# Six V-row gathers of the first block moved in among its U-row gathers

**Profile.** The page is one execution under the profiler, slowest core; times in us unless marked ns, Lnnn a source line. Parts: engine busy times, 40 slices in busy tenths (PEclk is TensorE's granted clock), DMA queues, the critical chain, the costliest instruction groups (busy, mean ns, idle before and its releaser), DMA issues.

```text
span 3426.8 us, 44703 instructions
## 1 busy us (share of the span) xinstructions
PE 2366.0 (69%) x15137; PEld 1299.2 (38%) x15137; DVE 2307.4 (67%) x5581; ACT 905.0 (26%) x2550; POOL 2281.4 (67%) x2091
## 2 busy tenths in 40 slices
PE   7777646976847767768668867668757863344477
PEld 6556523654324345444244345444224420000011
DVE  3538888777787777767877777768786676444400
ACT  3423212332213223323124222324123311111122
POOL 1003875666767777776777777677777777777675
PEclk9989767988968879879778879879868875555555
DMA  5466898999999999999999999999999999999999
GB/s 158 135 237 203 305 348 309 397 381 377 354 336 395 408 388 413 409 407 404 394 366 400 408 392 413 408 406 407 407 363 401 408 398 352 400 409 409 409 402 370
DMA packets 401554, 1258.29 MB, mean 367 GB/s; under 512 B 43629, under 2 KB 107186, under 8 KB 394930
## 3 DMA queue, kind: packets, MB, share of 16 engines
q0 software_dynamic: 294912, 1073.87, 80.8%
q1 hardware_dynamic: 87986, 139.62, 11.4%
q10 hardware_dynamic: 18432, 41.95, 3.3%
HBM read 1232.18 MB, written 37.78 MB: 371 GB/s over the span
## 4 chain that ended last, share of the span: by engine, by line
POOL 24%; DMA 21%; PE 20%; DVE 20%; issue 9%; ACT 3%; DVEq 2%; ACTq 1%; SPq 0%; POOLq 0%
POOL u_ring L735 12%; PE zz L1616 12%; POOL v_ring L752 11%; DMA v_ring<-in_peer_v,idxT 9%; DMA u_ring<-in_peer_u,idx 8%; DVE u_ring L1170 6%; PE va L1616 3%; DMA u_ring<-in_peer_v,idxT 2%; PE rr L1616 2%; PE ox L1616 2%; POOL u_ring L752 1%; PE rr L1620 1%; DVE work L1503 1%; DVE work L1227 1%; DVE work L1446 1%
## 5 line engine op out<-in xcount | busy, mean ns | idle before, releaser
L735 POOL DMA_INDIRECT u_ring<-in_peer_u,idx x1024 | 1176.9, 1149 | 723.8 <-DVE work L1510 283.9
L752 POOL DMA_INDIRECT v_ring<-in_peer_v,idxT x960 | 1035.5, 1079 | 377.5 <-issue 235.7
L1170 DVE SCALAR_TENSOR_TENSOR u_ring<-u_ring,hn_t 128x1024 f32<-128x1024 f32 x896 | 1066.1, 1222 | 195.0 <-DMA u_ring<-in_peer_u,idx 190.8
L1616 PE MATMUL va<-v_ring,column 128*32 128x256 f32 x7680 | 769.4, 503 | 604.0 <-DMA v_ring<-in_peer_v,idxT 547.5
L1616 PE MATMUL zz<-work 128*128 128x256 f32 (+3 forms) x2880 | 649.6, 385 | 54.3 <-DVE work L1347 17.6
L1616 PEld LDWEIGHTS va<-v_ring,column 128*32 128x32 f32 x7680 | 196.9, 125 | 1143.1 <-DMA v_ring<-in_peer_v,idxT 902.0
L1616 PEld LDWEIGHTS zz<-work 128*128 128x128 f32 (+1 forms) x2880 | 477.6, 206 | 249.0 <-issue 139.6
L815 ACT ACTIVATE column<-onehot,wT 128x32 f32<-128x32 f32 x1024 | 284.8, 315 | 785.3 <-PE va L1616 749.6
L1170 DVE SCALAR_TENSOR_TENSOR u_ring<-u_ring,zz 128x1024 f32<-128x1024 f32 x128 | 156.2, 1221 | 170.0 <-DMA u_ring<-in_peer_u,idx 170.0
L1616 PE MATMUL rr<-work,later 128*128 128x512 f32 x144 | 97.3, 786 | 49.6 <-DVE work L1366 34.3
L1572 DVE TENSOR_TENSOR y_buf<-va,y_buf 128x1024 f32<-128x1024 f32 x8 | 9.8, 1220 | 171.8 <-PE va L1616 171.8
(11 more groups left out here) (314 smaller groups left out, 2745.5 us busy)
## 6 DMA issues: line engine op xcount, KB each, us to landing
work<-d_w SPq DMA_DIRECT2D x42, 1024.0 KB, 9.1
work<-in_w_out ACTq DMA_DIRECT2D x64, 512.0 KB, 9.7
u_ring<-in_peer_u,idx POOLq DMA_INDIRECT x1024, 11.8
v_ring<-in_peer_v,idxT POOLq DMA_INDIRECT x960
d_w<-in_w_in SPq DMA_DIRECT2D x14, 1024.0 KB, 12.9
work<-d_kT SPq DMA_DIRECT2D x36, 256.0 KB
work<-d_v SPq DMA_DIRECT2D x36, 256.0 KB, 6.7
w_q_t<-in_peer_w_q SPq DMA_DIRECT2D x1, 8192.0 KB, 25.6
```

The costliest lines, as they stand in the source:

```text
L735: g.indirect_dma_start(u_ring[:, n % RU, :], None, u_rows, bass.IndirectOffsetOnAxis(idx[b % 2][:, s:s + 1], 0)).then_inc(u_landed[n % RU] ...
L752: g.indirect_dma_start(v_row(n), None, v_rows, bass.IndirectOffsetOnAxis(idxT[b % 3][:, t:t + 1], 0)).then_inc(v_landed[slot] if slot < RV ...
L1170: v.scalar_tensor_tensor(u_ring[:, m % RU, :], u_ring[:, m % RU, :], 1.0, token, ALU.mult, ALU.mult, accum_out=dots[:, s:s + 1]).then_inc( ...
L1616: return t_.matmul(out_, lhsT, rhs, start=start, stop=stop, skip_group_check=True)
```

**Starting point.**

- median of 3 runs: 3422.51 us (3419.3 to 3431.98)
- the profiled execution's own time: 3428.76 us
- its span in the trace: 3426.8 us
- busy share of the span: PE 69%, VectorE 67%, GpSimd 67%, ScalarE 26%
- gathers (queue q0, software_dynamic): 1073.87 MB, 80.8% of the 16 DMA engines' span
- HBM over the span: 371 GB/s

**Computes.**

```python
def peer_ffn(hn, w_q, sub_keys_1, sub_keys_2, u_table, v_table):
    ...
    best, ci = lax.top_k(cand, PEER_TOPK)
    ...
    experts = e1 * N_KEYS + e2
    gates = jax.nn.softmax(best, axis=-1)
    ...
    def block(args):
        xb, eb, gb = args
        u = u_table[eb]
        act = jax.nn.gelu(jnp.einsum('thkd,td->thk', u, xb).astype(jnp.float32)) * gb
        vv = v_table[eb]
        return jnp.einsum('thk,thkd->td', act.astype(vv.dtype), vv)

def hybrid_layer(...):
    ...
    x = x + jnp.einsum('bsc,cd->bsd', mix, w_out)
    x = x + peer_ffn(rms_norm(x, norm2_w), peer_w_q, peer_sub_keys_1, peer_sub_keys_2, peer_u, peer_v)
```

**Patch.** Six entries of the list `ORDER` change place. V rows 0 to 5 of block 0 are taken out from behind U row 127 and put in one by one ahead of U rows 24, 32, 40, 48, 56 and 64. The first V row behind U row 127 is now V row 6. Nothing else changes: neither the buffers, nor the order in which VectorE and TensorE consume the rows, nor any computation.

```diff
-ORDER = list(issue_order())
+ORDER = [row for row in issue_order() if row not in [("v", n) for n in range(RV - 2)]]
+for _n in range(RV - 2):
+    ORDER.insert(ORDER.index(("u", 24 + 8 * _n)), ("v", _n))
```

**Forecast.** The prediction took block 0's U rows, issued by GpSimd, to bound the kernel where the change acts. Its terms summed as 3422.5 + 5 - 0.5, about 3427 us, with a range of 3416 to 3439 us.

**After the run.** Change in run time: +0.19%.

| | before | after |
|---|---|---|
| median of 22 runs | 3424.28 us (3412.26 to 3434.35) | 3430.91 us (3424.72 to 3439.55) |
| ratio to before, 95% interval | | 1.0019 (1.0011 to 1.0027) |
| span in the trace | 3426.8 us | 3433.6 us |

The ratio is 6.5 us of 3424.28 (3.8 to 9.2): a small loss that is clear of noise. From here on a result is given as the ratio and, behind it, the microseconds that it makes of the kernel before's median.

What follows compares the result with a forecast made beforehand.

Steps and rivals of the forecast that it cites:

- the end of the U rows sets the time: Block 0, 360 to 640 us: GpSimd's U-row issues are 36.3% of the chain of waits, their landing 10.7%; weights follow.
- six issues put the U rows back by 7.4 to 13.7 us: GpSimd, block 0: six V-row issues of 0.94 to 1.98 us, 0.30 us between issues, delay the U rows behind them.
- about half of this is absorbed: Block 0's U rows: full U ring or VectorE busy with the mixer absorbs about half, leaving some 5 us.
- hardly anything returns behind the U rows (0.5 us): Behind block 0's U rows: early V rows only lengthen TensorE's 10.90 us idle for ScalarE; 0.5 us subtracted in the sum.
- later blocks give nothing back: Later blocks: DMA is nine tenths busy or more and the same rows are left to gather.
- The strongest way to a slower end, 3441 us: Block 0: nothing absorbed, 13.7 us, last U row landing about 5 us later; chance of over 0.5% slower 0.09.
- The forecast sum: Whole kernel: 3422.5 us + 5 for the later U rows - 0.5 returned, about 3427 us.

**Why the prediction was right, and where its reasons were thinner than its number.**

The main cause of the loss: the six V-row gathers are issued by GpSimd, one after the other with the U rows of block 0, and every issue put ahead of U rows delays the last U row, the weights and all that follows. Six extra one-element gathers in the same places, which move hardly any bytes and leave the V rows where they were, made the kernel 5.5 us slower (ratio 1.0016, 1.0003 to 1.0029), twelve 9.9 us (1.0029, 1.0017 to 1.0042). Six loads of as many bytes, issued by ScalarE in the same stretch and read in table order, cost nothing (0.9988, 0.9978 to 0.9999). The change itself cost 6.5 us (1.0019, 1.0011 to 1.0027), from 3424.28 to 3430.91 us.

**That the end of the U rows sets the time: held.** Counted from the moment when ScalarE copies out block 0's indices, the last sum came after 225.8 us in place of 220.0. From the weights to the copy of the next block's indices it was 55.2 us before and 55.3 us after, and between 55.1 and 55.3 us in every kernel that was tried. A delay ahead of the weights passes through unchanged.

**That six issues put the U rows back by 7.4 to 13.7 us: held.** In the changed kernel's trace they took 9.1 us with their gaps. With all six put right ahead of the last U row, that row was issued 9.9 us later and the kernel took 7.9 us more (1.0023, 1.0012 to 1.0034).

**That about half of this is absorbed, where the ring of U rows is full or VectorE is busy, which leaves 5 us: held in the main; the share was an estimate.** By the traces the last sum was 5.8 us later, so about a third of the 9.1 us was absorbed; of twelve one-element gathers, which took 20.4 us with their gaps, half was (the last sum came 10.0 us later). The full ring shows as the reason in part: GpSimd's waits for a free U buffer between 340 and 545 us fell from 14.0 to 10.0 us with the change, and to 12.4 us with six one-element gathers. At one place it can be followed: the first V row took 2.3 us, and the wait ahead of U row 28 shrank from 2.04 to 0.80 us, so that row 28 was issued when it would have been anyway. What is not absorbed reaches VectorE: its waits for U rows to land grew from 15.1 to 20.4 us.

How far this goes is uncertain, since two traces of one order differ by 3 us and more. Some 3 us of the delay arose in the changed kernel's trace only between U rows 104 and 116, 75 us and more behind the last moved V row, where GpSimd's issues took 1.59 us each (25.43 / 16) in place of 1.13 (20.30 / 18). The prediction has no such step, and with one-element gathers at the same places none is seen.

That a full ring takes up issues entirely is not shown: V rows put only into two such waits of 4.6 us, three in each, made the kernel slower by the ratio 1.0020 (1.0010 to 1.0030), 6.8 us, and by its median 2.6 us, while its one trace, of the shortest run, has the last sum on time (218.4 us against 220.0). One-element gathers in the same waits gave 2.7 us (0.9995 to 1.0022 as a ratio). What costs there stays open.

**That hardly anything returns behind the U rows (0.5 us): held, it was nothing.** No row stood behind the 0.5 us. TensorE's idle time in front of ScalarE's work grew from 10.90 to 11.99 us, and GpSimd waited 13.01 us at once for a free V buffer. The V rows that came early only waited. What ScalarE waits for in turn is VectorE, which works for 44 of the 55 us behind the weights, mostly at choosing the next block's experts; the V rows do not shorten that.

**That later blocks give nothing back: held.** Counted from the copy of block 0's indices, the weights of the eight blocks come 5.7, 10.1, 9.5, 6.7, 8.2, 7.3, 7.1 and 7.9 us later than before. The delay wanders by some microseconds but does not go away.

**The strongest way to a slower end, 3441 us, did not come about.** It had nothing absorbed and the last U row landing about 5 us later. That row landed within 5.17 us of its issue, where it had taken 6.13.

The forecast sum was 4.5 us against 6.5 us measured (3.8 to 9.2), so the sum's terms had the right size; 3430.91 us lies within 3416 to 3439 us. That range is wider than the effect, so the time alone says little for the reasons; the runs with one-element gathers do.

**What to carry to other kernels.**

Where one engine issues all gathers in one sequence, price a moved gather by its issue on that engine, in the stretch where it goes and not where it comes from; here the kernel lost about 1 us per gather, with whole rows as with single elements. Before an early transfer is called useful, look at what the consumer does after it: here a wait for another engine swallowed every microsecond gained. And do not take an issuing engine's idle time for a free place before it is timed: here gathers fitted into it, and yet the runs did not show them to be free.

**What the runs showed of the hardware that was not expected.**

GpSimd's issue of a gather often takes twice as long beside VectorE's sums of U rows. In the eight traces, between 320 and 545 us, 201 issues met no such sum: 172 of them took 0.9 us and none over 1.32. Of 352 that lay wholly under these sums, 189 took 2.0 us and 40 took 0.9. GpSimd and VectorE from 484 to 500 us of the kernel before, where the sums (each ends in a READ_ACCUMULATOR) follow one another:

```profile
485.72 0.08 DVE L1170 DVE_READ_ACCUMULATOR u_ring<-u_ring,hn_t 128x1 f32 x1
...
486.86 0.08 DVE L1170 DVE_READ_ACCUMULATOR u_ring<-u_ring,hn_t 128x1 f32 x1
...
486.91 1.99 POOL L735 DMA_INDIRECT u_ring<-in_peer_u,idx  x1 [0.30 <-issue]
...
488.01 0.08 DVE L1170 DVE_READ_ACCUMULATOR u_ring<-u_ring,hn_t 128x1 f32 x1
...
489.20 1.98 POOL L735 DMA_INDIRECT u_ring<-in_peer_u,idx  x1 [0.30 <-issue]
```

The issues start 2.29 us apart and the sums end 1.14 to 1.15 us apart: one gather to every two sums.

The Trainium skill, "SBUF — State Buffer", section "Who interferes with whom", says that a VectorE instruction with two inputs in SBUF contends with a GpSimd instruction that reads SBUF. The sums have two such inputs, a gather reads its indices from SBUF, and the traces fit it: 0.94 us per issue without a sum beside it and 1.99 us under sums. No run here took the sums away, so that they are the cause is not shown. The size of a gather, on the other hand, hardly matters to its issue: 128 elements of 4 bytes took 0.95 to 2.00 us, 128 rows of 4 KB 0.94 to 1.98 us.
